# A hybrid attention and state-space step on eight cores: squares, h and dt of the next passes issued sooner, the softmax end reordered, and the state part on four PSUM banks

## The chip, the cores and the metric

The kernel runs on all 8 cores of one Trainium2 chip, every core with the same program and its own share of the tokens; the cores exchange nothing. A time is device microseconds of the slowest core. The engines are called as the profile calls them: PE is TensorE (matmul), DVE is VectorE, ACT is ScalarE, POOL is GpSimd, and SP is the queue that starts most transfers.

## What is computed

One layer of a streaming encoder, float32 throughout: a combined input projection feeds a windowed attention and a state-space branch with a causal convolution; both are gated, projected and merged.

```python
h = rmsnorm(x, norm_w)
q, k, v, z_a, xbc, z_b, dt_raw, g_a, g_b = jnp.split(h @ w_in, split_points(SPLITS), axis=-1)
q, k = rmsnorm(q, q_norm_w), rmsnorm(k, k_norm_w)       # per head of 64
attn = swa_prompt(q, k, v, rel_table, sinks)            # or swa_sample, with the cache
...
xbc = causal_conv(xpad, conv_w, conv_b)                 # 4 taps, then silu
xs, bm, cm = jnp.split(xbc, [D_SSD, D_SSD + N_GROUPS * D_STATE], axis=-1)
dt = jax.nn.softplus(dt_raw + dt_bias)
y, h_last = ssd_scan(xs, dt, -jnp.exp(a_log), bm, cm, h0)
y = rmsnorm((y + d_skip * xs) * jax.nn.silu(z_b), ssd_norm_w)
o_a = (attn * jax.nn.silu(z_a)) @ w_o_attn
merged = jax.nn.sigmoid(g_a) * o_a + jax.nn.sigmoid(g_b) * (y @ w_o_ssd)
x = x + merged @ w_out
```

In `ssd_scan` the scores `cm bm^T` times a decay weigh `x*dt` inside a chunk (here "intra"), `cm` times the carried state gives the rest ("inter"), and the state is decayed and added to.

## The kernel before, in words

**Work of a core.** 2048 prompt tokens and 64 sample tokens; each core owns 256 prompt tokens and 8 sample tokens (264 columns, `DENSE`). For the state, a core also runs the convolution of all earlier prompt tokens, again in every core: four **passes** over 4, 3, 4 and 3 tiles of 128 tokens (`PASS_TILES`), nearest tokens first. Pass 1 also takes the core's own columns.

**The stream.** `STREAM` lists the weight tiles (128 output channels, 512 KB each) in the order in which PE uses them: v, k, q, eight zb, then per pass B0, B1, x0 to x7 (pass 1 also C0 and C1), then za, ga/oa in turns, gb, ob, out. Four slots hold weights. SP loads tile i+4 once PE is through with tile i; ACT makes its high part (`high_w`, L741), DVE or POOL the low part (`low_w`, L1164 and L580), and `project` on PE multiplies 8 x 3 times per piece (L1667 to L1669). Every engine walks its own hand-written list; nothing but semaphores ties them.

**One convolution tile.** PE projects; ACT copies the pieces from PSUM (L838) and does the first tap (L852); in pass 1 POOL then saves three columns (`keep_tails`, L573 to L575); DVE does three taps (L1337); ACT applies silu (L861 to L864); PE transposes the tile one or two steps later (`turn`, L1843); DVE weighs x (`weigh_x`, L1351); PE multiplies it into the state (`make_state`, L1856). `turn` waits until `weigh_x` has emptied bank 3.

**h of the next pass.** While pass p runs, the squares of pass p+1 give its scale: for passes 2 to 4, POOL loads row tiles (`load_row`, L636, one buffer), ACT squares them (`square_row`, L745), POOL takes roots (`row_roots`) and spreads them over columns (`spread_pass`), PE broadcasts them (`mean`, L1696), ACT copies (`root`, L767), DVE scales (`scale`, L1201), ACT makes h's high part (`high_h`, L757), DVE its low part (`low_h`, L1210). `NEXT_LATER` shifts these steps within a pass.

**dt.** `project_dt` (L1799, L1800) needs the whole h of its pass; then `turn_dt`, `dt_bias`, `dt_exps` on ACT, `dt_tables` in two stages on DVE (L1285 to L1291, and L1294 to L1303), `cumulate` on PE (L1820, L1821), `dt_decays` on DVE (L1313 to L1322), `decay_exps`, `dt_weights`. The second `mean` of a pass waits for `dt_decays`, which still reads its bank 7. `DT_BEHIND` says behind which tile dt of a pass is projected; the other steps follow from it.

**Attention's end.** Five units u; per unit PE does `scores`, `turn_probs` (L1768), one zb tile and `attend` (L1781); ACT `exps` (L801, L803), `zb_copy` (L912), `copy_turned` (L812), `copy_attended` (L818). From zb2 on, all zb tiles but one and dt of pass 1 use bank 0, so each waits until ACT has copied the one before.

**The state part** runs beside the tiles za, ga, oa (`BESIDE_SSD`, step i is its tile i). Unit 0 has its steps start, turn, mix, first, second at i = 3, 4, 5, 7, 8, unit 1 at 9 to 14, and unit 2 (8 columns) start 15, turn 16, pick 17, mix 18, first 20, second 21. "first" and "second" are the two groups of 8 heads: `ssd_inter` (bank 6), `ssd_intra` (bank 5, and the product for the state in bank 7) on PE, `ssd_y` and `ssd_state` on DVE. Both groups share bank 6 and bank 5:

```python
if i:
    pe.wait_ge(S["s_y1"], i)       # ssd_inter: bank 6 read by ssd_y of the group before
if i:
    pe.wait_ge(S["s_y2"], i)       # ssd_intra: the same for bank 5
```

## Time and profile before

| | |
|---|---|
| runs shown | 661.44, 663.48 and 664.7 us, median 663.48 |
| the profiled execution | 661.01 us, span of its slowest core (core 0) 659.1 us |
| spans of the eight cores | 659.1, 657.1, 657.9, 651.0, 658.3, 650.5, 654.8, 647.5 us |
| mean granted clock of PE | 0.971 to 0.984 |
| busy, core 0 | PE 609.4 us (92%), DVE 438.7, ACT 355.0, POOL 75.4 |

The span is that of one core; 1.9 us lie around it, and the profiled execution is 2.5 us below the median. A row of a timeline gives start, duration, engine, line, operation, out<-in; in square brackets stand the idle time ahead of it and what ended it. The granted clock of a stretch is the mean of two levels, 1.2 and 2.4 GHz, written as a share of the higher.

### The profile page before, as it was taken

The page shows a single profiled execution, that of the slowest core. Times are in us where ns is not written, and L with a number is a line of the kernel's source. Part 1 is how long each engine was busy: PE and PEld are TensorE (multiplying, and loading weights), DVE is VectorE, ACT ScalarE, POOL GpSimd, SP SyncE. Part 2 cuts the span into 40 slices and gives each one's busy share as a digit, 9 for nine tenths or more (in the row PEclk, how much of TensorE's full clock was granted, in tenths as well). Part 3 has the DMA queues.
Part 4 walks back from the last instruction along what each step waited for, and adds up shares of the span by engine and source line. Part 5 has one row for each costly group of instructions (what it writes and reads, how often), then busy time and mean ns, then how long its engine had stood idle before and what let it go on. Part 6 is the DMA issues. An engine that isn't in the chain of part 4 may idle for free.

```text
span 659.1 us, 13144 instructions; the slowest of 8 cores (647.5 to 659.1 us)
## 1 busy us (share of the span) xinstructions
PE 609.4 (92%) x4508; PEld 583.2 (88%) x4508; DVE 438.7 (67%) x777; ACT 355.0 (54%) x643; POOL 75.4 (11%) x115
## 2 busy tenths in 40 slices
PE   6999988799999998798899999999997989998797
PEld 5898988689999997798799999899996989998797
DVE  3879888406655577669567885866798773555654
ACT  4568768625665463657265654585483543264431
POOL 0120034401031015000020002000021110000000
PEclk8999999899999999989899999999998998899799
DMA  8654561112322245212152134633341333349453
GB/s 223 190 164 139 173 219 65 66 40 98 121 96 96 97 118 172 99 65 96 33 173 85 65 96 120 174 103 105 124 151 65 129 112 113 106 129 268 140 166 125
DMA packets 30944, 81.07 MB, mean 123 GB/s; under 512 B 3232, under 2 KB 13344, under 8 KB 30880
## 3 DMA queue, kind: packets, MB, share of 16 engines
q1 hardware_dynamic: 27248, 67.60, 32.7%
q0 software_dynamic: 3632, 12.64, 6.5%
q8 instruction: 37, 0.61, 0.4%
q14 instruction: 27, 0.22, 0.1%
HBM read 77.23 MB, written 2.73 MB: 121 GB/s over the span
## 4 chain that ended last, share of the span: by engine, by line
PE 61%; DVE 16%; issue 8%; ACT 8%; DMA 6%; DVEq 1%; ACTq 0%; POOL 0%; SPq 0%; POOLq 0%
PE banks L1667 16%; PE banks L1668 15%; PE banks L1669 15%; DMA w_lo_f<-w_tiles 5%; DVE w_lo L1164 3%; DVE shared L1337 3%; PE banks L1856 3%; PE banks L1843 2%; DVE hp_f L1201 2%; ACT w_hi L741 1%; PE banks L1799 1%; PE banks L1800 1%; ACT shared L803 1%; DMA ho_hi_f<-x_t 1%; DVE shared L1252 1%
## 5 line engine op out<-in xcount | busy, mean ns | idle before, releaser
L1667 PE MATMUL banks<-hp,w_hi 128*128 128x258 f32 (+2 forms) x544 | 168.5, 310 | 4.3 <-DVE w_lo L1164 4.3
L1668 PE MATMUL banks<-hp,w_hi 128*128 128x258 f32 (+2 forms) x544 | 164.9, 303 | 0.0
L1337 DVE SCALAR_TENSOR_TENSOR shared<-shared,params_sb 128x385 f32<-128x385 f32 (+3 forms) x126 | 96.0, 762 | 103.4 <-POOL shared L575 53.7
L1669 PE MATMUL banks<-hp,w_lo 128*128 128x258 f32 (+2 forms) x544 | 164.8, 303 | 0.0
L741 ACT ACTIVATE w_hi<-w_lo_f 128x1024 fp32r<-128x1024 f32 x110 | 115.5, 1050 | 83.5 <-DMA w_lo_f<-w_tiles 83.4
L1164 DVE TENSOR_TENSOR w_lo<-w_lo_f,w_hi 128x1024 fp32r<-128x1024 f32 x103 | 126.9, 1233 | 49.7 <-ACT w_hi L741 48.6
L1667 PE MATMUL banks<-ho_hi,w_hi 128*128 128x264 f32 (+3 forms) x432 | 133.1, 308 | 6.1 <-ACT at_hi_f L912 3.5
L1668 PE MATMUL banks<-ho_lo,w_hi 128*128 128x264 f32 (+3 forms) x432 | 128.3, 297 | 0.0
L1669 PE MATMUL banks<-ho_hi,w_lo 128*128 128x264 f32 (+3 forms) x432 | 128.2, 297 | 0.0
L1667 PEld LDWEIGHTS banks<-hp,w_hi 128*128 128x128 f32 x544 | 104.7, 192 | 5.0 <-issue 4.6
L1668 PEld LDWEIGHTS banks<-hp,w_hi 128*128 128x128 f32 x544 | 104.5, 192 | 0.1
L1669 PEld LDWEIGHTS banks<-hp,w_lo 128*128 128x128 f32 x544 | 104.2, 192 | 0.0
L1667 PEld LDWEIGHTS banks<-ho_hi,w_hi 128*128 128x128 f32 x432 | 83.5, 193 | 9.7 <-issue 9.0
L1668 PEld LDWEIGHTS banks<-ho_lo,w_hi 128*128 128x128 f32 x432 | 83.6, 194 | 0.9 <-issue 0.5
L1669 PEld LDWEIGHTS banks<-ho_hi,w_lo 128*128 128x128 f32 x432 | 83.4, 193 | 0.0
L838 ACT ACTIVATE shared<-banks 128x258 f32<-128x258 f32 (+3 forms) x72 | 30.1, 420 | 77.9 <-PE banks L1669 77.8
L1667 PE MATMUL banks<-at_hi,w_hi 128*128 128x264 f32 x128 | 38.8, 303 | 2.2 <-DVE shared L1502 1.6
L852 ACT ACTIVATE shared<-shared,params_sb 128x385 f32<-128x385 f32 (+3 forms) x42 | 34.6, 823 | 8.4 <-ACT shared L838 7.2
L1668 PE MATMUL banks<-at_lo,w_hi 128*128 128x264 f32 x128 | 37.8, 295 | 0.0
L1669 PE MATMUL banks<-at_hi,w_lo 128*128 128x264 f32 x128 | 37.6, 294 | 0.0
L864 ACT ACTIVATE shared<-shared 128x512 f32<-128x512 f32 (+1 forms) x40 | 22.9, 572 | 19.4 <-DVE shared L1337 19.2
L1856 PE MATMUL banks<-shared 128*128 128x128 f32 x224 | 30.7, 277 | 0.0
(245 smaller groups left out, 892.6 us busy)
## 6 DMA issues: line engine op xcount, KB each, us to landing
w_lo_f<-w_tiles SPq DMA_DIRECT2D x110, 512.0 KB, 3.6
row_tile<-x_rows POOLq DMA_DIRECT2D x10, 512.0 KB, 3.8
hp_f<-x_t SPq DMA_DIRECT2D x2, 1032.0 KB, 12.6
hp_f<-x_t POOLq DMA_DIRECT2D x2, 1032.0 KB, 9.4
hp_f<-acs_dram POOLq DMA_DIRECT2D x2, 1024.0 KB, 11.1
hp_f<-x_t SPq DMA_DIRECT2D x2, 776.0 KB, 6.1
hp_f<-x_t POOLq DMA_DIRECT2D x2, 776.0 KB, 7.5
shared<-x_t SPq DMA_DIRECT2D x1, 1056.0 KB, 13.2
```

The source lines that it names most:

```text
L741: act.activation(w_hi[:, i % SLOTS, :, :], w_raw[:, i % SLOTS, :, :], ACT.Copy).then_inc(S["w_hi_ready"], 1)
L838: act.activation(pre[:, slot, at:at + n], bank_of(s)[:, 0:n], ACT.Copy).then_inc(S["act_emptied"], 1)
L852: act.activation(acc[:, i % 3, H0:at], pre[:, slot, H0:at], ACT.Identity, bias=conv_wb[:, c, TAPS:TAPS + 1], scale=conv_wb[:, c, H0:TAPS]) ...
L864: last = act.activation(acc[:, i % 3, LEAD:PASS_COLS[p]], acc[:, i % 3, LEAD:PASS_COLS[p]], ACT.Silu)
L1164: dve.tensor_tensor(w_lo[:, i % SLOTS, :, :], w_raw[:, i % SLOTS, :, :], w_hi[:, i % SLOTS, :, :].bitcast(FP32), ALU.subtract).then_inc(S[ ...
L1201: last = dve.scalar_tensor_tensor(h[:, k, :], x[:, k, :], params[:, A_NORM + k:A_NORM + k + 1], mean_place(b)[1], ALU.mult, ALU.mult)
L1337: ins = dve.scalar_tensor_tensor(acc[:, i % 3, H0:n], pre[:, slot, j:n - H0 + j], conv_wb[:, c, j:j + 1], acc[:, i % 3, H0:n], ALU.mult, A ...
L1667: pe.matmul(out, w_hi[:, w, k, :], hi[:, k, :], start=k == 0, stop=False)
L1668: pe.matmul(out, w_hi[:, w, k, :], lo[:, k, :], start=False, stop=False)
L1669: mm = pe.matmul(out, w_lo[:, w, k, :], hi[:, k, :], start=False, stop=k == KT - 1)
L1843: mm = pe.transpose(banks[:, 3, m * P:(m + 1) * P], acc[:, slot, LEAD + m * P:LEAD + (m + 1) * P], ident)
L1856: mm = pe.matmul(banks[:, 5 + i % 2, 0:P], b_tok[:, p % 2, m, g * P:(g + 1) * P], xw[:, i % 2, m, :], start=m == 0, stop=m == PASS_TILES[p ...
```

## The change

**Rows and h.** The squares of row 0 and row 1 are taken at the first tile of pass 1, and row j+2 at tile j (before: row j). POOL issues the load of row j+2 behind `keep_tails` of tile j. `NEXT_LATER` falls from 3 to 1 in pass 1 and from 0 to -1 in pass 2, so mean, root, scale, high and low of pass 2's h come two tiles sooner, those of pass 3's one. POOL takes the second roots, and spreads pass 3, behind C0 (before: C1, and the first tile of pass 2).

**dt.** dt of pass 2 is projected behind C0 (before: C1), and everything that follows from it one tile or more sooner. For passes 2 to 4 DVE does both stages of `dt_tables` in one tile.

**Softmax end.** ACT copies zb before the exponentials, takes pass 1's second `high_h` at u = 2, ahead of the last exponentials; dt's first piece is projected ahead of the last `turn_probs`.

**State part.** inter of the second group goes to bank 3, intra of the second group to bank 4, with waits on the x and b products that use them. DVE does `ssd_state` ahead of `ssd_y`. ACT does `x_mine_rows(0)` one step sooner. `pick_mine` is cut in two, and the intra products of unit 2 stand in the middle of a tile's 24 matmuls.

```diff
-DT_BEHIND = {("C", 1, 1) if p == 2 else t: p for t, p in DT_BEHIND.items()}
+DT_BEHIND = {("C", 0, 1) if p == 2 else t: p for t, p in DT_BEHIND.items()}
...
+    INTER, INTRA = (6, 3), (5, 4)
+    HALFWAY = {15 + 3: ("pick", OT), 15 + 6: ("first", OT), 15 + 7: ("second", OT)}
-    NEXT_LATER = {p: 3 if p == 1 else 0 for p in PASS_TILES}
+    NEXT_LATER = {1: 1, 2: -1, 3: 0, 4: 0}
... POOL
             load_row(0)
+            load_row(1)
...
-                    load_row(PASS_STEP[t] + 1)
-                    if PASS_STEP[t] == ROW_GROUPS[0]:
+                    load_row(PASS_STEP[t] + 2)
+                    if PASS_STEP[t] == ROW_GROUPS[0] - 2:
                         row_roots(0, ROW_GROUPS[0])
                         spread_pass(2)
-                    if t == ("C", 1, 1):
+                    if t == ("C", 0, 1):
                         row_roots(*ROW_GROUPS)
-                if 1 < t[2] < PASSES and PASS_STEP[t] == 0:
-                    spread_pass(t[2] + 1)
+                        spread_pass(3)
+                if t == ("B", 0, 3):
+                    spread_pass(4)
... ACT
             for u in range(UNITS):
-                copy_turned(u)
+                if u == UNITS - 1:
+                    copy_dt(1, [0])
+                if u != 3:
+                    copy_turned(u)
+                if ZB_BEFORE + 2 + u < KT:
+                    zb_copy(ZB_BEFORE + 2 + u)
+                if u == 2:
+                    high_h(second)
+                    copy_attended(2)
+                    copy_turned(3)
                 if u + 2 < UNITS:
                     exps(u + 2)
                 if ZB_BEFORE + 2 + u < KT:
-                    zb_copy(ZB_BEFORE + 2 + u)
                     high_w(AT["zb", ZB_BEFORE + 2 + u, 0] + AHEAD)
-                else:
-                    copy_dt(1, [0])
-                copy_attended(u)
-                if u == 2:
-                    high_h(second)
+                if u != 2:
+                    copy_attended(u)
...
-                if p == 1 and j < len(ROW_ORDER):
-                    square_row(j)
+                if p == 1 and j + 2 < len(ROW_ORDER):
+                    square_row(j + 2)
...
                     if kind == "start":
+                        if u == OT:
+                            x_mine_rows(0)
                         ssd_decays(u, 0)
... DVE
-                for stage in range(2):
-                    if i - stage in DT_TABLES:
-                        dt_tables(DT_TABLES[i - stage], stage)
+                if i in DT_TABLES:
+                    dt_tables(DT_TABLES[i], 0)
+                    if DT_TABLES[i] > 1:
+                        dt_tables(DT_TABLES[i], 1)
+                if i - 1 in DT_TABLES and DT_TABLES[i - 1] == 1:
+                    dt_tables(1, 1)
...
+                        ssd_state(u, g)
                         ssd_y(u, g)
-                        ssd_state(u, g)
... PE, ssd_inter and ssd_intra
-                if i:
-                    pe.wait_ge(S["s_y1"], i)
+                if g:
+                    pe.wait_ge(S["s_xdt"], i + 1)
+                elif u:
+                    pe.wait_ge(S["s_y1"], i - 1)
...
-                if i:
-                    pe.wait_ge(S["s_y2"], i)
+                if g:
+                    pe.wait_ge(S["s_b_kept"], u + 1)
+                elif u:
+                    pe.wait_ge(S["s_y2"], i - 1)
...
+                if u == UNITS - 1:
+                    project_dt(1, [0])
                 turn_probs(u)
...
+                if i in HALFWAY:
+                    project(t, source, ks=range(KT // 2))
+                    kind, u = HALFWAY[i]
+                    if kind == "pick":
+                        pick_mine(1)
+                    else:
+                        ssd_intra(u, ("first", "second").index(kind))
+                    project(t, source, ks=range(KT // 2, KT))
```

ACT in the softmax end, before, from unit 2's turned probabilities (L812) to those of unit 3; L801 and L803 are the last exponentials, L912 a zb copy, L757 pass 1's second high part of h:

```order
L812 ACTIVATE shared<-banks 128x1024
L801 ACTIVATE shared<-shared 16x8
L803 ACTIVATE shared<-shared 16x128 x8
L912 ACTIVATE at_hi_f<-banks 128x264
L741 ACTIVATE w_hi<-w_lo_f 128x1024
L818 ACTIVATE at_lo_f<-banks 128x8x64
L757 ACTIVATE hp<-hp_f 128x8x258
L812 ACTIVATE shared<-banks 128x1024
```

and after the change (its lines are 4 higher):

```order
L816 ACTIVATE shared<-banks 128x1024
L916 ACTIVATE at_hi_f<-banks 128x264
L761 ACTIVATE hp<-hp_f 128x8x258
L822 ACTIVATE at_lo_f<-banks 128x8x64
L816 ACTIVATE shared<-banks 128x1024
L805 ACTIVATE shared<-shared 16x8
L807 ACTIVATE shared<-shared 16x128 x8
L745 ACTIVATE w_hi<-w_lo_f 128x1024
```

The last exponentials moved from the front of this piece to behind the zb copy, the high part and unit 3's turned probabilities.

DVE over the first stages of pass 2, before (L1164 is a weight tile's low part, L1337 with 385 columns the taps of a pass 2 tile, here B1's and x0's; L1294 to L1303 are stage two of dt's tables; stage one stands ahead of L1362):

```order
L1164 TENSOR_TENSOR w_lo<-w_lo_f,w_hi 128x1024
L1337 SCALAR_TENSOR_TENSOR shared<-shared,params_sb 128x385 x3
L1294 SCALAR_TENSOR_TENSOR tables<-tables 128x48 x3
L1295 SCALAR_TENSOR_TENSOR tables<-tables 128x48
L1296 TENSOR_SCALAR tables<-tables 128x48
L1297 SCALAR_TENSOR_TENSOR tables<-tables 128x48
L1299 TENSOR_TENSOR tables<-tables,consts_sb 128x48
L1303 SCALAR_TENSOR_TENSOR tables<-tables,a_exp 128x48
L1164 TENSOR_TENSOR w_lo<-w_lo_f,w_hi 128x1024
L1337 SCALAR_TENSOR_TENSOR shared<-shared,params_sb 128x385 x3
```

and after (stage two is L1308 to L1317, stage one ends right ahead of it; L1178 is the low part, L1351 the taps of B0 and B1, L1376 the add to the state):

```order
L1308 SCALAR_TENSOR_TENSOR tables<-tables 128x48 x3
L1309 SCALAR_TENSOR_TENSOR tables<-tables 128x48
L1310 TENSOR_SCALAR tables<-tables 128x48
L1311 SCALAR_TENSOR_TENSOR tables<-tables 128x48
L1313 TENSOR_TENSOR tables<-tables,consts_sb 128x48
L1317 SCALAR_TENSOR_TENSOR tables<-tables,a_exp 128x48
L1376 COPY state<-banks 128x128
L1178 TENSOR_TENSOR w_lo<-w_lo_f,w_hi 128x1024
L1351 SCALAR_TENSOR_TENSOR shared<-shared,params_sb 128x385 x3
L1376 COPY state<-banks 128x128
L1178 TENSOR_TENSOR w_lo<-w_lo_f,w_hi 128x1024
L1351 SCALAR_TENSOR_TENSOR shared<-shared,params_sb 128x385 x3
```

Stage two moved from behind the taps of B1 to ahead of the taps of B0, and ahead of the low part of x0's weights.

ACT at the start of the state part's unit 2, before (L950 and L955 are `ssd_decays`, L741 a weight tile's high part, L935 `x_mine_rows`, L977 and L978 `ssd_rows`):

```order
L741 ACTIVATE w_hi<-w_lo_f 128x1024
L950 ACTIVATE shared<-hp_f,tables 64x8 x8
L955 ACTIVATE shared<-shared 64x8x8
L741 ACTIVATE w_hi<-w_lo_f 128x1024
L907 ACTIVATE shared<-banks 128x264
L935 ACTIVATE hp_f<-banks 64x512 x2
L977 ACTIVATE hp_f<-banks 64x256
L978 ACTIVATE hp_f<-banks 64x256
```

and after:

```order
L745 ACTIVATE w_hi<-w_lo_f 128x1024
L939 ACTIVATE hp_f<-banks 64x512
L954 ACTIVATE shared<-hp_f,tables 64x8 x8
L959 ACTIVATE shared<-shared 64x8x8
L745 ACTIVATE w_hi<-w_lo_f 128x1024
L911 ACTIVATE shared<-banks 128x264
L939 ACTIVATE hp_f<-banks 64x512
L981 ACTIVATE hp_f<-banks 64x256
L982 ACTIVATE hp_f<-banks 64x256
```

One of the two `x_mine_rows` moved ahead of the decays and of the next weight tile.

## Rows read from the trace of the kernel before

**Rows 1.** PE's waits over the span: engine, line, released by: total, times, longest us
```profile
PE banks L1667 <- ACT at_hi_f L912: 3.5, 2, 2.6
...
PE banks L1924 <- DVE shared L1445: 2.2, 1, 2.2
PE banks L1887 <- ACT hp_f L935: 1.8, 1, 1.8
PE banks L1946 <- DVE state L1461: 1.7, 1, 1.7
```

**Rows 2.** The same view, from 235 to 335 us (end of pass 1, pass 2)
```profile
PE banks L1843 <- DVE shared L1351: 4.9, 5, 1.4
PE banks L1799 <- DVE hp L1210: 4.2, 2, 2.5
PE banks L1820 <- DVE tables L1303: 4.2, 1, 4.2
```

**Rows 3.** Stretches: length, busy of PE, PEld, DVE, ACT, POOL; clock, DMA, GB/s
```profile
121.00:125.00 4.00, 3.87 (x19) 3.90 (x20) 0.67 (x1) 4.00 (x4) 2.39 (x1) 0.57 0.00 0
279.00:287.00 8.00, 8.00 (x32) 7.78 (x32) 5.07 (x13) 0.61 (x2) 0.00 (x0) 0.63 0.01 2
319.70:325.00 5.30, 5.26 (x34) 4.54 (x35) 3.25 (x6) 0.38 (x1) 0.00 (x0) 0.73 0.01 3
541.50:543.80 2.30, 2.30 (x22) 2.28 (x21) 1.56 (x2) 0.38 (x1) 0.00 (x0) 1.00 0.47 126
543.80:548.60 4.80, 4.80 (x28) 4.65 (x27) 1.23 (x1) 1.36 (x3) 0.00 (x0) 0.64 0.13 54
557.20:561.80 4.60, 4.60 (x27) 4.60 (x26) 3.98 (x9) 1.27 (x2) 0.00 (x0) 0.63 0.16 62
564.20:569.00 4.80, 4.80 (x27) 4.77 (x27) 2.81 (x8) 1.06 (x1) 0.05 (x1) 0.64 0.16 61
```

**Rows 4.** Timeline, ACT and PE at the softmax end
```profile
121.13 0.56 PE L1667 MATMUL banks<-ho_hi,w_hi 128*128 128x264 f32 x1 [2.56 <-ACT at_hi_f L912]
...
128.58 0.64 PE L1768 MATMUL banks<-consts_sb,shared 16*128 16x16 f32 x8 [1.25 <-DVE shared L1262]
...
122.32 1.91 ACT L757 ACTIVATE hp<-hp_f 128x2064 fp32r<-128x2064 f32 x1
```

**Rows 5.** Timeline, DVE in the first stages of pass 2
```profile
265.47 2.07 DVE L1337 SCALAR_TENSOR_TENSOR shared<-shared,params_sb 128x385 f32<-128x385 f32 x3 [4.98 <-ACT shared L852]
...
269.71 0.19 DVE L1285 TENSOR_SCALAR tables<-tables 128x48 f32<-128x48 f32 x1 [2.05 <-ACT tables L895]
...
275.83 0.52 DVE L1294 SCALAR_TENSOR_TENSOR tables<-tables 128x48 f32<-128x48 f32 x2
...
278.38 0.21 DVE L1303 SCALAR_TENSOR_TENSOR tables<-tables,a_exp 128x48 f32<-128x48 f32 x1
...
281.63 0.20 DVE L1313 COPY tables<-banks 128x48 f32<-128x48 f32 x1
...
283.68 0.21 DVE L1322 TENSOR_TENSOR tables<-tables,later 128x48 f32<-128x48 f32 x1
```

**Rows 6.** Timeline, ACT's first taps and POOL's save in pass 1; row_tile's transfers
```profile
188.16 1.09 ACT L852 ACTIVATE shared<-shared,params_sb 128x841 f32<-128x841 f32 x1 [0.20 <-ACT shared L838]
...
197.98 1.09 ACT L852 ACTIVATE shared<-shared,params_sb 128x841 f32<-128x841 f32 x1 [0.20 <-ACT shared L838]
...
189.38 0.19 POOL L573 COPY tails<-shared 128x3 f32<-128x3 f32 x1 [4.66 <-ACT shared L852]
...
DMA to landing us min/median/max: 3.7/3.8/4.1
```

**Rows 7.** Timeline, DVE in the state part
```profile
496.52 0.68 DVE L1445 TENSOR_TENSOR shared<-banks,shared 128x512 f32<-128x512 f32 x1
...
502.09 0.43 DVE L1384 TENSOR_TENSOR at_lo<-at_lo_f,at_hi 128x264 fp32r<-128x264 f32 x1
...
535.15 0.68 DVE L1404 TENSOR_TENSOR shared<-banks,tables 64x512 f32<-64x512 f32 x1 [0.31 <-DVE hp_f L1392]
```

More of the change, by code:

```diff
@@ L1075, in _ @@
                 p, j = t[2], PASS_STEP[t]
+                if i == 0:
+                    square_row(0)
                 if len(PIECES[t]) > 1:
                     copy_conv(t, [0])
+                if i == 0:
+                    square_row(1)
                 if i:
@@ L1126, in _ @@
                         if u == OT:
-                            x_mine_rows(0)
                             x_mine_rows(1)
@@ L1441, in ssd_y @@
                 x = x_own[:, :, u * P:(u + 1) * P] if u < OT else x_mine
-                v = [z[:, 0:BANK].rearrange("p (k n) -> p k n", n=P)[:, :, 0:n] for z in (banks[:, 6, :], banks[:, 5, :])]
+                v = [banks[:, b, 0:BANK].rearrange("p (k n) -> p k n", n=P)[:, :, 0:n] for b in (INTER[g], INTRA[g])]
                 dve.wait_ge(S["s_inter"], i + 1)
@@ L1864, in ssd_products @@
                     pe.wait_ge(S["s_gb_masked"], u)
+                    pe.wait_ge(S["s_y2"], 2 * u)
                 else:
@@ L1871, in ssd_products @@
                 else:
-                    pe.wait_ge(S["s_y2"], 2 * u)
                     for g in range(2):
@@ L1881, in ssd_turn_x @@
                 for g in halves:
+                    if u and not g:
+                        pe.wait_ge(S["s_y1"], 2 * u)
                     if u or g:
@@ L1888, in ssd_turn_x, with pick_mine @@
                     mm.then_inc(S["s_x_turned"], 1)
-            def pick_mine():
+            def pick_mine(part):
                 pe.wait_ge(S["s_rows"], 2)
                 pe.wait_ge(S["s_b_kept"], OT + 1)
-                pe.wait_ge(S["s_y1"], 2 * OT)
-                for k in range(KT):
+                pe.wait_ge(S["s_y1"], 2 * OT - 1)
+                for k in (range(5), range(5, KT))[part]:
                     pe.matmul(banks[:, 6, k * MINE:(k + 1) * MINE], x_rows[0:SAMPLE, k * P:(k + 1) * P], pick,
                               start=True, stop=True)
+                if not part:
+                    return
                 for g in range(2):
@@ L1920, in ssd_inter @@
                     pe.wait_ge(M["state_s_in"], 16)
-                if i:
-                    pe.wait_ge(S["s_y1"], i)
+                if g:
+                    pe.wait_ge(S["s_xdt"], i + 1)
+                elif u:
+                    pe.wait_ge(S["s_y1"], i - 1)
                 for k in range(4):
-                    mm = pe.matmul(banks[:, 6, k * P:k * P + n], st[:, (4 * g + k) * P:(4 * g + k + 1) * P], queries,
+                    mm = pe.matmul(banks[:, INTER[g], k * P:k * P + n], st[:, (4 * g + k) * P:(4 * g + k + 1) * P], queries,
                                    start=True, stop=True)
@@ L1936, in ssd_intra @@
                     f = (8 * g + h) * HEAD
-                    mm = pe.matmul(banks[o, 5, h // 2 * P:h // 2 * P + n], xdt[0:r, f:f + HEAD], mix[0:r, 8 * g + h, 0:n],
+                    mm = pe.matmul(banks[o, INTRA[g], h // 2 * P:h // 2 * P + n], xdt[0:r, f:f + HEAD], mix[0:r, 8 * g + h, 0:n],
                                    start=True, stop=True)
@@ L1987, in _ @@
                     project(("zb", ZB_BEFORE + 2 + u, 0))
-                else:
-                    project_dt(1, [0])
                 attend(u)
@@ L2015, in _ @@
                     pe.wait_ge(S["gated_lo"], KT)
-                project(t, (at_hi, at_lo) if t[0] == "oa" else None)
+                source = (at_hi, at_lo) if t[0] == "oa" else None
+                if i in HALFWAY:
[6 more added lines that the diff above has]
+                    project(t, source, ks=range(KT // 2, KT))
+                else:
+                    project(t, source)
                 if i == 0:
@@ L2033, in _ @@
                     if kind == "pick":
-                        pick_mine()
+                        pick_mine(0)
                     if kind == "mix" and u == OT:
@@ L2038, in _ @@
                         ssd_inter(u, 0)
-                        ssd_intra(u, 0)
+                        if u < OT:
+                            ssd_intra(u, 0)
                     if kind == "second":
                         ssd_inter(u, 1)
-                        ssd_intra(u, 1)
+                        if u < OT:
+                            ssd_intra(u, 1)
                     if kind == "mean":
```

## The prediction

> **What bounds the kernel now.** I read the waits of PE first, then the granted clock by stretches, then timelines around the longest waits. PE is busy 92% of the span and every core shows nearly the same waits, so what counts is the time in which PE waits and the time in which it runs at 1.2 instead of 2.4 GHz. In the softmax end PE waits twice for a zb copy, 3.5 us together, the longer one 2.56 us [rows 1, 4]. From the end of pass 1 to the end of pass 2 it waits 4.9 us for `weigh_x` (5 times), 4.2 for h's low part (2 times) and 4.2 for dt's tables (once), 13.3 us in all [rows 2]. In the state part it waits 2.2, 1.8 and 1.7 us [rows 1]. The clock comes on top: 0.57 over 4.0 us behind the 2.56 us wait, 0.63 over 8.0 us behind the dt wait, 0.73 over 5.3 us behind the last h wait, and three stretches of 0.63 or 0.64 over 4.6 to 4.8 us in unit 2 of the state part, one of them right behind 2.3 us of products with 8 columns, themselves at 1.00 [rows 3]; ahead of the other two stand the like. A stretch of length L at clock c loses at most L x (1 - c): 1.7, 3.0, 1.4, and three times 1.7 us. The sum below is against the profiled execution (661.0 us); the median of the runs is 2.5 us above it.
>
> **Softmax end.** On ACT the last exponentials stood ahead of the copy of zb6 that frees bank 0, and ahead of h's high part at 122.32 [rows 4]. Now both stand ahead of them. That takes 2.56 us of wait and the 1.7 us of slow clock behind it. The shorter zb wait (3.5 - 2.56 = 0.9) shrinks to some 0.2, since `attend` of the same unit still waits for ACT: 0.7 gained. The 1.25 us wait for the last probabilities [rows 4] is filled by dt's first piece; but that piece needs bank 0, which the copy of zb7 frees only behind the last exponentials and a weight tile's high part, so a wait of about the same length takes its place: 0. A new wait of 0.5 us stands at the last `attend`, now behind dt's copy. Gain 2.6 + 1.7 + 0.7 - 0.5 = **4.5 us**; bounds 2.5 (the clock falls all the same) and 5.5 (the new waits are none).
>
> **Pass 1.** PE has no wait here, so the moved steps (two tiles sooner, the same work) gain nothing and lie in idle time of DVE and ACT. What can cost is the row loads: the load of row j+2 is issued behind POOL's save of tile j and squared at the end of the same tile on ACT, where before a whole tile lay between. The save starts 0.13 us behind the first tap (188.16 + 1.09 to 189.38) and is 0.5 us long; the transfer takes 3.8 us [rows 6]. So the row is there about 4.8 us behind the tap, the square takes 1.2, and the copies, silu and the next tap 3.6: a cycle of 9.6 us on ACT against PE's 9.8 (197.98 - 188.16) [rows 6]. Hidden with 0.2 us to spare; cost 0, bounds 0 and 3 us (a transfer at the longest of its rows, 4.1, makes 0.1 us a tile; three banks hold back the rest). The same holds for POOL's roots and the spreading of pass 3, which now lie between the saves of C0 and C1.
>
> **Pass 1 to pass 2.** h is ready two tiles ahead of dt's projection, so both h waits (4.2) and the 1.4 us of slow clock go. One `weigh_x` wait (1.1) at C0 stays, since it is DVE's taps that are late there. dt's tables: DVE stood idle 4.98 us ahead of B0's taps at 265.47 and 2.05 us for the exponentials [rows 5]; stages one (269.71 to about 272.3, 2.6 us) and two (275.83 to 278.59, 2.3 us without its own gap) now fill that idle time, ahead of B0's taps. The sums of dt are then asked for one tile sooner and wait some 0.4 us instead of 4.2; x0's low part, which stands behind the tables on DVE, costs another 0.4. Who waits next: `mean` of pass 3 comes one tile sooner too, and its second block waits for `dt_decays` (281.63 to 283.89, 2.3 us [rows 5]), which stands behind B1's taps (2.07 us [rows 5]), which wait for ACT's first tap of B1. Walked through both queues, PE is through with x0 and its transpose some 3.3 us ahead of the decays' end. So 3.3 us of new wait at this `mean`, and I leave the 3.0 us of slow clock behind it in place: a wait of 2.56 us had the clock fall, one of 3.3 should too. Behind that DVE has scaling, low parts and taps without a gap in x3 to x6, and of the remaining `weigh_x` waits (4.9 - 1.1 - 0.7) some 1.9 stay. Before: 13.3 + 3.0 + 1.4 = 17.7. After: 1.1 + 0.8 + 3.3 + 3.0 + 1.9 = 10.1. Gain **7.6 us**; bounds 3 (the decays 2 us later, and the DVE queue passes it on) and 12 (decays in time, clock kept).
>
> **Passes 3 and 4.** The second stage (2.3 us) now stands ahead of the low part, the taps and the `weigh_x` that PE's next transpose waits for. PE had at most 1.5 us to spare at those two transposes, by the walk: 0.8 us lost in pass 3; in pass 4 the wait grows by 1.6 while the 0.8 for the tables goes, 0.8 lost. Together **-1.6 us**, bounds -3 and 0.
>
> **State part, units 0 and 1.** With bank 3 for inter and bank 4 for intra, the second group's inter no longer waits for `ssd_y` (2.2 [rows 1]), and `ssd_state` ahead of `ssd_y` on DVE frees bank 7 about at once (1.7 to 0.3). But the tile oa0 needs the last low part of the gated attention, at 502.09 on DVE [rows 7], and that stands behind the first group's `ssd_state` and `ssd_y` (from 496.52 [rows 7]) as before; only contention with POOL in it changes. PE arrives 3.9 us sooner and waits 3 us more: oa0 starts about 0.9 us sooner. **+0.9**, bounds 0 and 2. Unit 1 had no wait.
>
> **State part, unit 2.** PE's 1.8 us wait for `x_mine_rows` [rows 1] falls to 0.3, as this now ends right behind DVE's product at 535.15 [rows 7] (0.68 long) and 0.6 us of ACT. But ACT takes it ahead of `ssd_decays` and of the next weight tile's high part, which so come 2.3 us later; DVE's low part and the second half of x stand behind these, and `pick_mine` needs both rows. It then waits about 2.7 us, where it had no wait. The 1.7 us of slow clock behind the picks may go: left in, since the wait stands there now. With the later end of the pick spread over a tile, net **-0.7**, bounds -2.5 and +1.5.
> The other two products lie 0.95 us and 1.8 us apart by half a tile, where they were 2.5 us in one piece. The clock fell behind pieces of 2.3 us and more [rows 3], and no wait or piece below 1.8 us has a fall behind it, so I take both as gone: 2 x 1.7 = 3.4, less 0.4 for a wait for the state. **+3.0**, bounds 0 and 3.4.
>
> **The sum.** 4.5 + 0 + 7.6 - 1.6 + 0.9 - 0.7 + 3.0 = 13.7 us. From the profiled execution 661.0 - 13.7 = 647.3; from the median 663.5 - 13.7 = 649.8, and I predict **650 us**. Behind the state part (gb, ob, out) PE is fed by weight transfers that start when PE has used a slot, so the tail moves along with PE and takes nothing back.
>
> **Rivals.** (a) DVE becomes the bound from pass 2 on: decays, scaling and `weigh_x` pass the delay on, the clock falls twice, and passes 3 and 4 take the full 3 us. For it: DVE has 4.98 + 2.05 us of idle time there [rows 5] and the change uses it all; against it: nothing is added to DVE. Gain 4.5 + 3 - 3 + 2 = 6.5: 657 us. (b) More falls away than I took: decays in time for `mean`, the clock kept there and behind the pick. Gain 5 + 12 - 1 + 1 + 1 + 3 = 21 at most, near 18: 645.5 us. (c) Slower: ACT starves for rows in pass 1. The place is `square_row` at the end of tiles 0 to 7. The price is the row's landing time over 4.0 us, once per tile, less 1.2 us in the last four, whose PE cycle is 11 us. It decides when that eats 13.7 + 3.3 us: (17 + 4.8) / 8 = 2.7, so from 6.7 us to landing; at 7 us it gives 8 x 3.0 - 4.8 = 19 us, 663.5 - 13.7 + 19 = 669. Against it: ten transfers, none over 4.1 us [rows 6]. By the Trainium skill ("SBUF — State Buffer", section "SBUF: two separate sides") a transfer that GpSimd issues cannot get its descriptors written while VectorE runs an operation that takes both shared ports, and the loads now go out just as DVE begins its taps. An estimate by its figures, 620 ns alone and 3100 ns overlapped, puts the landing at 6.3 us and the result near the point of no gain. The rows do not bear that out: such loads went out beside DVE's work before too, and the spread is 3.7 to 4.1 us [rows 6]. (d) The steps do not move in time, as each still waits for the same late input: 663 us. The order shows that they do move, and the idle time is there.
>
> **Chances.** The forecast with its own range, 647 to 655: 0.60. (a) 0.18, (b) 0.13, (c) 0.04, (d) 0.05. The range 644.5 to 659 takes in (a) and (b) and holds about 0.85 less what the unknown bounds add; I call it 8 in 10. Within 0.5% (about what a measurement of this kernel can tell from no change) is 660.2 to 666.8: (d) and the far end of (a), 0.08. Slower: 0.05. Faster: 0.87.
>
> **What would show it.** Right: no wait for a zb copy over 0.5 us and no clock below 1.00 near 121 us; no wait for h's low part (L1210); one wait of about 3 us at `mean` of pass 3's second block, released by `dt_decays`, in place of that for L1303; slow clock behind it; oa0 waiting about 3 us for L1384; a wait near 2.7 us at the pick; clock 1.00 behind both products of unit 2. Wrong: idle time of ACT for row_tile that shows up as PE waits in pass 1, `weigh_x` waits in pass 2 above 5 us, or the clock low behind pieces under 2 us.

## The result, and the profile after

The changed kernel takes 657.0 us at the median of 19 runs, the kernel before 664.0 in 19 runs beside it. The ratio is **0.987**, 95% interval 0.984 to 0.989; it leaves out the runs in which a whole die ran slower, which the medians hold. Gains in us are worked out here as one minus the ratio, times 663.5, the median of the kernel before: 8.8 us less (7.2 to 10.4). Forecast: 13.7 us less. The profiled execution takes 653.7 us; its slowest core is core 7 with 651.8 us (before: core 0 with 659.1).

PE's waits on core 7 after the change (engine, line, released by: total, times, longest us):

```profile
PE banks L1860 <- DVE shared L1365: 8.1, 8, 2.4
...
PE banks L1684 <- DVE at_lo L1398: 3.9, 1, 3.9
PE banks L1713 <- DVE tables L1336: 3.6, 1, 3.6
...
PE banks L1914 <- ACT hp_f L982: 2.6, 1, 2.6
...
PE banks L1816 <- ACT at_hi_f L916: 1.3, 1, 1.3
```

All four new waits were forecast, with their sizes: oa0 on the last low part of the gated attention (3.9, forecast 3), `mean` on `dt_decays` (3.6, forecast 3.3), the pick (2.6, forecast 2.7), dt's first piece on bank 0 (1.3, about 1.25). The waits of [rows 1] and [rows 2] for zb, h, tables, `ssd_y` and `ssd_state` are gone or below 1.3 us. So the missing 5 to 8 us (13.7 forecast, 8.8 by the ratio, 5.7 by the stages below) are for the most part not in a wait that was overlooked. The granted clock has them. Four stretches of core 7 around the pick, before the change (length; busy of PE, PEld, DVE, ACT, POOL; clock, DMA, GB/s):

```profile
535.00:541.00 6.00, 4.30 (x37) 4.12 (x36) 4.76 (x13) 2.65 (x6) 1.79 (x2) 1.00 0.42 140
541.00:545.00 4.00, 4.00 (x34) 3.84 (x34) 1.56 (x2) 1.68 (x6) 0.32 (x1) 1.00 0.32 109
545.00:549.00 4.00, 4.00 (x35) 3.84 (x35) 1.52 (x4) 1.84 (x4) 0.00 (x0) 1.00 0.17 39
549.00:554.00 5.00, 5.00 (x45) 5.00 (x43) 1.70 (x4) 1.06 (x1) 0.00 (x0) 1.00 0.52 202
```

and after it:

```profile
535.00:541.00 6.00, 4.54 (x22) 4.51 (x22) 1.56 (x2) 2.21 (x5) 1.03 (x1) 0.66 0.23 85
541.00:545.00 4.00, 4.00 (x19) 3.78 (x18) 0.06 (x1) 1.25 (x3) 0.00 (x0) 0.50 0.00 0
545.00:549.00 4.00, 4.00 (x27) 3.74 (x27) 1.69 (x4) 0.79 (x3) 0.00 (x0) 0.73 0.34 101
549.00:554.00 5.00, 5.00 (x44) 5.00 (x43) 1.57 (x2) 1.16 (x2) 0.00 (x0) 1.00 0.42 132
```

Before, core 7 had no slow clock behind the pick; core 0 had 0.64 over 4.8 us [rows 3]. After, the clock falls to 1.2 GHz (0.50) behind the pick's wait: 6 x 0.34 + 4 x 0.50 + 4 x 0.27 = 5.1 us on core 7, and about 1.7 on core 0 (0.57 over 4 us). Six of the eight cores lose 5.1 us there, core 2 loses 3.4 and core 0 1.7. Over the whole stage from unit 1 to the y mean the slow clock took between 0 (core 7) and 6.8 us before, 3.4 at the median of the cores, and takes 5.1 at the median after.

For every stage I took the time between two points of PE's work, from the traces, as the median of all eight cores (us). Each column is one profiled execution. The last five columns are experiments told below.

| stage | before | after | softmax | rows, h, dt | state | x_mine back | all six |
|---|---|---|---|---|---|---|---|
| first scores to end of pass 1's dt | 53.5 | 49.3 | 49.1 | 58.7 | 59.0 | 50.2 | 49.5 |
| to pass 1's state of x0 | 60.3 | 61.0 | 60.3 | 61.0 | 60.3 | 61.0 | 61.0 |
| to pass 2's | 100.5 | 95.0 | 100.3 | 95.0 | 100.3 | 95.0 | 94.6 |
| to pass 3's | 73.1 | 70.7 | 73.9 | 70.7 | 73.8 | 70.7 | 69.8 |
| to pass 4's | 66.9 | 68.6 | 66.9 | 68.6 | 66.9 | 67.8 | 66.9 |
| to unit 0's first inter | 50.8 | 50.7 | 50.8 | 50.9 | 50.8 | 50.7 | 50.7 |
| to unit 1's first inter | 30.4 | 30.9 | 30.9 | 31.0 | 31.5 | 30.9 | 28.2 |
| to the y mean | 52.7 | 56.1 | 52.6 | 51.9 | 53.5 | 50.1 | 49.2 |
| to PE's last | 76.6 | 76.6 | 76.6 | 77.1 | 75.8 | 75.4 | 74.6 |
| scores to PE's last | 566.0 | 560.3 | 561.0 | 565.2 | 572.8 | 552.3 | 544.7 |

### The profile page after: what moved, and what is told of

It reads as the page before. It is cut to its first block, busy times and chain, and to the rows that moved or that the text cites. A ratio compares the mean times of both kernels' runs of the same rounds, so it can differ in the third digit from the quotient of the medians.

```text
span 651.8 us, 13156 instructions; the slowest of 8 cores (643.5 to 651.8 us)
## 1 busy us (share of the span) xinstructions
PE 606.1 (93%) x4508; PEld 579.6 (89%) x4508; DVE 439.9 (67%) x777; ACT 354.1 (54%) x643; POOL 73.4 (11%) x115
## 4 chain that ended last, share of the span: by engine, by line
PE 57%; DVE 17%; issue 10%; ACT 9%; DMA 6%; DVEq 1%; ACTq 0%; POOL 0%; SPq 0%; POOLq 0%
PE banks L1684 15%; PE banks L1686 14%; PE banks L1685 14%; DMA w_lo_f<-w_tiles 5%; DVE w_lo L1178 3%; DVE shared L1351 3%; PE banks L1873 3%; ACT w_hi L745 2%; PE banks L1860 2%; DVE hp_f L1215 2%; PE banks L1816 1%; PE banks L1817 1%; DMA ho_hi_f<-x_t 1%; ACT shared L807 1%; DVE shared L1365 1%
## 5 line engine op out<-in xcount | busy, mean ns | idle before, releaser
L1351 DVE SCALAR_TENSOR_TENSOR shared<-shared,params_sb 128x385 f32<-128x385 f32 (+3 forms) x126 | 96.0, 762 | 99.3 <-POOL shared L577 55.5
L1178 DVE TENSOR_TENSOR w_lo<-w_lo_f,w_hi 128x1024 fp32r<-128x1024 f32 x103 | 126.7, 1230 | 49.0 <-ACT w_hi L745 46.3
L842 ACT ACTIVATE shared<-banks 128x258 f32<-128x258 f32 (+3 forms) x72 | 29.8, 419 | 55.9 <-PE banks L1686 55.9
L1684 PEld LDWEIGHTS banks<-at_hi,w_hi 128*128 128x128 f32 x128 | 24.9, 194 | 7.5 <-issue 7.5
## 6 DMA issues: line engine op xcount, KB each, us to landing
hp_f<-x_t SPq DMA_DIRECT2D x2, 1032.0 KB, 13.4
```

Of the source, the lines that this page charges most:

```text
L842: act.activation(pre[:, slot, at:at + n], bank_of(s)[:, 0:n], ACT.Copy).then_inc(S["act_emptied"], 1)
L1178: dve.tensor_tensor(w_lo[:, i % SLOTS, :, :], w_raw[:, i % SLOTS, :, :], w_hi[:, i % SLOTS, :, :].bitcast(FP32), ALU.subtract).then_inc(S[ ...
L1351: ins = dve.scalar_tensor_tensor(acc[:, i % 3, H0:n], pre[:, slot, j:n - H0 + j], conv_wb[:, c, j:j + 1], acc[:, i % 3, H0:n], ALU.mult, A ...
L1684: pe.matmul(out, w_hi[:, w, k, :], hi[:, k, :], start=k == 0, stop=False)
```

## The parts alone

Each of these is the kernel before with one part of the change's diff. The parts share no line; `square_row(0)` and `(1)` go with the rows.

**Softmax end alone.**

> The kernel before with the softmax end of the change alone. The forecast gave this part 4.5 us (bounds 2.5 to 5.5), so a ratio of 0.9932. Between the first scores and the end of dt of pass 1 the changed kernel is 4.2 us shorter than the one before (median of eight cores, 49.3 against 53.5 us). If the parts add up, the gain here is near 4.2 us, ratio 0.994. Rival: what pass 1 then waits for (its rows of x and h) takes part of it back, under 2 us gained, ratio above 0.997.

Ratio 0.990 (0.986 to 0.994).

**Rows, h and dt alone.**

> The kernel before with rows, h and dt of the change alone, the two stages of the dt tables in one tile included. Forecast: 7.6 - 1.6 = 6.0 us gained, ratio 0.991. By the stages of the two traces (x0 of pass 1 to x0 of pass 3: 3.4 + 2.1 + 2.4 us shorter; x0 to x7 of pass 3: 2.0 longer) it should be about 6, ratio 0.991. Rival: part of those stages' gain comes from the softmax end handing h of pass 1 over sooner, then 3 us or less, ratio above 0.995.

Ratio 0.990 (0.986 to 0.993), near the 0.991 expected.

**State part alone.**

> The kernel before with the state part of the change alone. Forecast: 0.9 - 0.7 + 3.0 = 3.2 us gained, ratio 0.995. Theory now: the forecast read the clock loss of unit 2 off core 0, where it was large (granted clock 0.79 and 0.74 in two stretches of the state part); core 7 had 1.00 in the same stretches and nothing to win there, while the new wait of 2.6 us at the pick makes the clock fall to 0.50 behind it. From the first inter product to the y mean the changed kernel takes 86.9 us at the median of eight cores and the one before 83.2. So this kernel should be 3 to 4 us slower than before, ratio 1.004 to 1.006, with the waits for at_lo (3.9 us) and at the pick (2.6 us) in it.

Ratio 1.006 (1.003 to 1.008): slower, by 2.3 to 5.3 us, where the forecast had 3.2 us gained. Its trace has both waits, 3.9 us for the last low part (here L1387) and 2.6 at the pick (core 5). By stages the state part costs less here, 85.2 us from unit 0's first inter to the y mean against 83.1 before and 86.9 in the changed kernel: the slow clock behind the pick takes 1.7 us on five cores and 5.1 on three. The product of the three ratios is 0.985, against 0.987 for the whole, so the parts add up within their intervals. The softmax end by ratio gained 6.6 us (4 to 9), by stage 4.2 to 4.4; the table shows why. In these two other kernels, with the old softmax end, it takes 58 us and more on most cores, not 53.5. DVE and POOL in such a kernel (rows, h, dt alone, core 0):

```profile
129.53 2.35 POOL L580 TENSOR_TENSOR w_lo<-w_lo_f,w_hi 128x1024 fp32r<-128x1024 f32 x1 [2.02 <-ACT w_hi L743]
129.60 2.29 DVE L1266 TENSOR_TENSOR shared<-shared 16x8 f32<-16x8 f32 x1
...
132.00 0.19 DVE L1267 RECIPROCAL shared<-shared 16x8 f32<-16x8 f32 x1
132.30 1.21 DVE L1268 TENSOR_TENSOR shared<-shared 16x1024 f32<-16x1024 f32 x1
```

and the same place in the profile before (core 0):

```profile
126.56 0.15 DVE L1260 TENSOR_TENSOR shared<-shared 16x8 f32<-16x8 f32 x1
126.81 0.19 DVE L1261 RECIPROCAL shared<-shared 16x8 f32<-16x8 f32 x1
127.10 1.22 DVE L1262 TENSOR_TENSOR shared<-shared 16x1024 f32<-16x1024 f32 x1
127.39 3.17 POOL L580 TENSOR_TENSOR w_lo<-w_lo_f,w_hi 128x1024 fp32r<-128x1024 f32 x1 [2.93 <-ACT w_hi L741]
```

A sum of 16x8 numbers takes 0.15 us, or 2.29 where POOL began its low part 0.07 us sooner; it ends as POOL ends. The wait of 1.25 us for the last probabilities [rows 4] becomes 3.79, and the clock behind it falls to 0.50. Eleven of the sixteen core records of these two kernels have it, none of the eight before, and none of the 88 of the eleven kernels with the new order. The Trainium skill ("SBUF — State Buffer", section "SBUF: two separate sides") says that VectorE and GpSimd share one pair of ports as an exclusive lock, held for a whole instruction by whoever starts first, where the VectorE instruction has two inputs in SBUF and the GpSimd one reads SBUF. Both do here, and the trace agrees: 2.29 us, to the end of POOL's low part.

## The state part, taken apart

**The copy of the x rows back** (changed kernel, one step undone):

```diff
                     if kind == "start":
-                        if u == OT:
-                            x_mine_rows(0)
                         ssd_decays(u, 0)
                     if kind == "turn":
                         if u == OT:
+                            x_mine_rows(0)
                             x_mine_rows(1)
```

> The changed kernel with one step undone: the first copy of unit 2's x rows stands again behind the step of the turned x on ACT, as before. By the forecast its move is worth 1.5 us at the turned x and costs 2.7 at the pick. Theory: with the copy back, PE waits 1.7 us at the turned x (0.7 now) and not at the pick (2.6 now), and the clock stays at 1.00 on most cores: 1.6 us plus 2 to 4.5 us gained on the changed kernel, ratio to before 0.977 to 0.982. Rival (the wait is not the cause of the low clock): 1.6 us at most, ratio 0.984.

Ratio 0.977 (0.973 to 0.980), 6 to 7 us below the changed kernel. Core 7, PE's waits in the state part, and its stretches over and behind the pick:

```profile
PE banks L1683 <- DVE at_lo L1397: 3.9, 1, 3.9
PE banks L1905 <- ACT hp_f L939: 1.3, 1, 1.3
...
PE banks L1913 <- ACT hp_f L982: 0.3, 1, 0.3
```

```profile
536.00:540.00 4.00, 4.00 (x33) 3.84 (x33) 1.26 (x2) 0.56 (x3) 0.00 (x0) 1.00 0.34 121
540.00:544.00 4.00, 4.00 (x35) 3.84 (x34) 1.65 (x4) 1.47 (x4) 0.00 (x0) 1.00 0.39 131
544.00:549.00 5.00, 5.00 (x44) 4.98 (x42) 1.75 (x3) 2.39 (x3) 1.04 (x1) 1.00 0.54 150
```

The stage from unit 1 to the y mean falls from 56.1 to 50.1 us. So the moved copy costs 6.0 us, and the rest of unit 2's part gains 52.7 - 50.1 = 2.6. That the wait brings the clock down is shown by all kernels here: where PE waits 2.6 us ahead of the pick (changed kernel, state part alone, low part sooner, tables split), all 32 core records have a slow stretch behind it that takes 1.7 to 6.8 us; where the wait is gone and the products are spread (this kernel, the pick sooner, three edits, all six), none of 32 has one.

**The pick sooner.** In the trace after, the second x product (L1418, at 534.31 us) stands on DVE behind a weight's low part, that behind ACT's high part, and that behind the decays:

```profile
530.13 1.64 ACT L954 ACTIVATE shared<-hp_f,tables 64x8 f32<-64x8 f32 x8
...
532.02 1.04 ACT L745 ACTIVATE w_hi<-w_lo_f 128x1024 fp32r<-128x1024 f32 x1
...
533.17 1.23 DVE L1178 TENSOR_TENSOR w_lo<-w_lo_f,w_hi 128x1024 fp32r<-128x1024 f32 x1 [1.66 <-ACT w_hi L745]
534.31 0.68 DVE L1418 TENSOR_TENSOR shared<-banks,tables 64x512 f32<-64x512 f32 x1
...
536.46 1.87 PE L1914 MATMUL banks<-consts_sb,hp_f 64*128 64x8 f32 x10 [2.58 <-ACT hp_f L982]
```

```diff
+                if i == 16:
+                    ssd_x(OT, [1])
                 low_w(AT[t] + AHEAD)
...
-                    if kind == "turn":
+                    if kind == "turn" and u < OT:
                         ssd_x(u, [1])
... pick_mine
-                pe.wait_ge(S["s_b_kept"], OT + 1)
+                if part:
+                    pe.wait_ge(S["s_b_kept"], OT + 1)
```

> The changed kernel, with DVE's second x product of unit 2 ahead of the weight tile's low part at step 16 (that low part waits 1.7 us for ACT's high part, and the x product stands behind it), and with the first half of the pick no longer behind the copy of the b rows, which it does not read. Now PE waits 2.6 us at the pick, then runs 4 us (core 0) to 9 us (core 7) at a granted clock of 0.50 to 0.69. Theory: the rows are there at 534.0 instead of 536.4 us with PE ready at 533.9, so the wait falls below 0.5 us, the clock stays at 1.00, and 2.3 + 2 to 4.5 us are gained, ratio to before 0.9867 - 0.007 to 0.010 = 0.977 to 0.980. Rival: the clock falls because of the small products of the pick themselves; then only 2.3 us, ratio 0.983.

Ratio 0.974 (0.970 to 0.978), at or a little below the 0.977 to 0.980 expected. The same products, now behind a wait of 0.20 us, have no slow clock behind them (core 7):

```profile
530.00:534.00 4.00, 3.80 (x33) 3.62 (x31) 2.84 (x8) 3.91 (x15) 1.33 (x2) 1.00 0.44 131
534.00:538.00 4.00, 4.00 (x33) 3.82 (x33) 1.56 (x2) 1.17 (x4) 0.00 (x0) 1.00 0.41 137
538.00:543.00 5.00, 5.00 (x43) 4.84 (x42) 1.65 (x4) 1.78 (x5) 0.00 (x0) 1.00 0.29 105
```

The rival, that the small products alone bring the clock down, falls for the spread form. The stage is 49.2 us, 49.2 to 49.8 over the cores, where the kernel before spread from 49.3 (core 7) to 55.7.

**The last low part sooner.** `low_at(KT - 1)` moves on DVE from step 8 to step 7, between unit 0's first `ssd_state` and `ssd_y`:

```diff
-                if t == ("ga", 0, 0):
-                    low_at(KT - 1)
...
                         ssd_state(u, g)
+                        if u == 0 and g == 0:
+                            low_at(KT - 1)
                         ssd_y(u, g)
```

> The changed kernel, with DVE's last low part of the gated attention (the one that PE waits 3.9 us for at oa 0) taken out of its place behind ssd_y of unit 0's first group and put ahead of it. The source is there at 489.9 us, DVE comes to it at 495.6, PE is free at 492.4. Theory: the wait goes whole, and with it the slow stretch behind it (7 us at a granted clock of 0.76, 1.7 us): 3.9 + 1.7 = 5.6 us off the changed kernel, ratio to before 0.9867 - 0.0085 = 0.978. Rival: the wait is only handed on to unit 1's products, which need ssd_y of unit 0's second group, and at most 1.5 us are gained, ratio 0.984 or more.

Ratio 0.980 (0.976 to 0.984). The wait of 3.9 us is gone, but another took its place, on core 0:

```profile
PE banks L1887 <- DVE shared L1462: 2.8, 1, 2.8
PE banks L1914 <- ACT hp_f L982: 2.6, 1, 2.6
```

L1887 is unit 1's first product, which the change made wait for bank 4 (`s_y2`). By stage, unit 0's first inter to unit 1's gains 1.1 us (30.9 to 29.8): the rival was nearer. The ratio's interval does not tell it apart from 1.5 or 5.6 us; the stage does.

## The dt tables

`dt_tables` of passes 3 and 4 in two tiles again, of pass 2 in one:

> The changed kernel with the two stages of the dt tables of passes 3 and 4 in two tiles again, as before; pass 2 keeps both in one. The forecast put 0.8 us on each of the two passes for the joint stages. In the traces x0 to x7 of pass 3 is 2.0 us longer after the change, pass 4 the same within 0.1. Theory: 1.5 to 2 us gained in pass 3, none in pass 4, ratio to before 0.984. Rival: the 2.0 us of pass 3 come from h of pass 4 and its mean, not from the tables; then the ratio stays at 0.987.

Ratio 0.980 (0.976 to 0.984); the stages to pass 3's and to pass 4's x0 fall from 70.7 to 69.8 and from 68.6 to 66.9. So the joint stages cost 0.9 + 1.7 = 2.6 us, more than the 1.5 to 2 of the theory, in two places instead of one. The 1.7 is a mean of two forms: the changed kernel takes 67.8 us to pass 4's on four cores and 69.4 on the four whose clock falls once there.

## Towards a faster kernel

**Three edits together**: the last low part sooner, the pick sooner, the tables split.

> The changed kernel with three edits together: the last low part of the gated attention ahead of ssd_y, the pick's rows sooner on DVE, and the tables of passes 3 and 4 in two tiles. If the three causes are separate, their gains add: 5.6 + 5 + 1.5 = 12 us, ratio to before 0.969. If the waits are handed on from one to the next, less than 6 us, ratio 0.978 or more.

Ratio 0.967 (0.963 to 0.971); 551.9 us from the scores to PE's last, 8.4 below the changed kernel. By the ratio 13.2 us are gone from the changed kernel, where 12 were expected if the causes are separate. By stages, those ahead of the tail keep 10.6 us of gain, but the tail, from the y mean to PE's last, takes 79.8 us instead of 76.6. A weight comes late in it. On core 0, ACT in the tail:

```profile
595.05 1.06 ACT L745 ACTIVATE w_hi<-w_lo_f 128x1024 fp32r<-128x1024 f32 x1 [7.03 <-DMA w_lo_f<-w_tiles]
```

**The residual's x in four transfers**, behind ob 2 to ob 5, each with its two rows of tiles (`y_out[:, k:k + 2, :]`), and DVE waiting for all four:

> The kernel with the three edits together (ratio to before 0.967), and in it the residual's x (1056 KB, one transfer that lands in 13 us) in four transfers of 264 KB behind ob 2 to ob 5 instead of one behind ob 2. In its trace seven of eight cores wait 0.6 to 4.4 us for a weight's low part some 38 us behind the y mean; the weight transfer that was issued 3.8 us behind x lands after 11 us where the median is 4.3. Cores 2 and 3, with 0.6 us and none, take 74.7 us from the y mean to the end, the others 79.2 to 81.1. Theory: with the transfer in pieces no weight comes late, all cores take about 75 us, and 4 to 5 us go: ratio 0.960. Rival: the late weight comes of the state's stores or of what the other cores move at that time, and nothing changes: 0.967.

Ratio 0.965 (0.961 to 0.969). By ratio not told apart from 0.967; by stage the tail falls from 79.8 to 75.8 us, its longest core from 81.1 to 78.0, and no core has a wait above 1 us there for a weight. The tail is better read by its longest core than by the median, as the late weight is older than these edits. In the profile before it takes 73.8 to 81.3 us, and the longest is core 0, the slowest of that profile, whose PE waits there for a weight's low part (total, times, longest):

```profile
PE banks L1667 <- DVE w_lo L1164: 5.7, 3, 3.4
```

In each of the twelve kernels with the one transfer the longest core takes 79.0 to 84.5 us; in the two with four pieces, this one and all six edits, 78.0 and 75.1.

This kernel and the next two hold something that the others do not: in all their core records the granted clock stands evenly at 0.81 over stretches of 4 to 15 us, neither of the two levels that all other stretches are made of. On core 0 of this one:

```profile
574.00:588.00 14.00, 13.06 (x95) 12.69 (x94) 8.97 (x16) 7.32 (x13) 0.00 (x0) 0.81 0.98 258
595.00:609.00 14.00, 14.00 (x106) 14.00 (x105) 11.47 (x21) 7.08 (x10) 0.00 (x0) 0.81 0.52 165
```

Its cause is open. It weighs on the tails of these three, 5.7 us on this core, so they may understate what their edits gain.

**A weight's low part behind unit 0's state step** (`low_w` at step 8 after `ssd_y`):

> The three edits together, and in them DVE's low part of a weight tile at step 8 behind the state step of unit 0's second group instead of ahead of it. With the wait for at_lo gone, PE waits 2.8 us at the products of unit 1 for ssd_y of that group: the wait on bank 4 that the change added. That low part (1.23 us) stands ahead of it. Theory: the wait falls to 1.5 us and the gain is 1.3 us plus at most 1 us of clock, ratio 0.967 - 0.002 to 0.004 = 0.963 to 0.965. Rival: the low part of the weight is then late for its own tile and takes it back, 0.967.

Ratio 0.966 (0.962 to 0.970), which tells neither theory nor rival. The wait at unit 1's products is 1.7 instead of 2.8 us, the stage 28.2 instead of 29.8: the theory's size, by stage.

**dt's decays ahead of the taps**:

```diff
                 p, j = t[2], PASS_STEP[t]
+                if DT_SUMS.get(i) == 2:
+                    dt_decays(2)
                 taps(t)
...
-                if i in DT_SUMS:
+                if i in DT_SUMS and DT_SUMS[i] != 2:
                     dt_decays(DT_SUMS[i])
```

> The three edits together, and in them dt_decays of pass 2 ahead of the taps of its tile on DVE instead of behind them. PE waits 3.6 us at the mean of pass 3's second block for it (the 3.3 us of the forecast), and the granted clock behind is 0.74 in 6 us, which is 1.6 us (the forecast had 3.0). The sums are there at 265.8, DVE is free at 270.3, the taps end at 273.0 and the decays at 275.2. Theory: the decays end near 272.6, the wait falls to 1 us, and 2.6 + 1 to 1.6 us are gained, ratio 0.967 - 0.005 = 0.962. Rival: DVE is what bounds this stretch (the taps, now 2.3 us later, then hold ACT's silu and the turns back), and the stage from x7 of pass 1 to x0 of pass 2 keeps its 31.4 us: ratio 0.967.

Ratio 0.967 (0.963 to 0.972), no gain that a ratio shows. The wait moved (core 0):

```profile
PE banks L1864 <- DVE shared L1365: 6.7, 8, 1.3
...
PE banks L1864 <- ACT shared L877: 2.0, 2, 1.8
```

The wait at `mean` falls from 3.6 to 0.9 us, and the transposes behind it wait 2.0 us for ACT (none before) and 1.3 us more for DVE; the stage falls by 0.4 us. The rival holds: in this stretch DVE and ACT bound PE, and the 3.6 us were only where it showed.

**All six edits:**

> All edits that shortened a stage, together: the changed kernel, the low part of the gated attention ahead of ssd_y, the pick's rows sooner, the tables of passes 3 and 4 in two tiles, the residual's x in four transfers, the weight's low part at step 8 behind unit 0's state step, and dt_decays of pass 2 ahead of the taps. By stages, against the three edits together: the tail 79.8 to 75.9 us at the median of eight cores (3.9), the stage from unit 0's second inter product to unit 1's first 23.9 to 22.4 (1.5), the stage from pass 1 to pass 2 31.4 to 30.9 (0.5). If all of it holds: 5.9 us less than 0.967, so 0.958. If the tail's wait comes back with the new phase, 0.963.

Ratio **0.960** (0.955 to 0.964), 638.9 us at the median: 27 us faster than the kernel before, 18 us than the changed one. The spans of all cores lie between 631.4 and 636.5 us, with a mean clock of 0.994 or more. Its tail takes 74.6 us. Much of the gain is clock: the slow clock took 14.7 us of a core's span before (mean over the cores of span times one minus mean clock) and takes 2.6 here, 12 of the 21.3 us that lie between 566.0 and 544.7. The ratio's interval holds both the 0.958 and the 0.963 expected; the tail speaks for the first.

## Why the forecast was right, and where not

The time of 657.0 lies in the range, but not in the forecast's own, 647 to 655; by the ratio it is 654.7 (0.987 x 663.5), at the very end of that. The direction and every new wait were right; the sum was too large by 5 us, and by 8 if the stages are taken. Step by step, stages against terms:

- **Softmax end**, 4.5: measured 4.2. Right, though the clock still falls behind the wait for bank 0 on three of the cores (1.7 us each, near 130 us). Not foreseen: the new order also avoids a lock between DVE and POOL that costs the old one 5 us in some executions, which is the likely reason that ratios show more than the stages (8.8 against 5.7). For the runs of the kernel before this is inferred, since its own profile fell into the other form. The spans bear it out: the mean over the eight cores is 654.5 us in that profile and 657.3 at the median of the twelve other executions that the ratios of the parts rest on, 2.8 more; in the changed kernel the profile, 648.0, is like the others, 648.6.
- **Pass 1 rows**, 0: measured -0.7 at its start. ACT stood idle 21.3 us for seven rows, each 3.6 to 4.5 us to landing, and PE did not wait. Rival (c) did not happen, nor did the 6.3 us to landing estimated there.
- **Pass 1 to pass 2**, 7.6: measured 5.5 + 3.3 = 8.8, the 3.3 being 73.1 to 69.8, without pass 3's tables. Right. The sizing of the slow clock behind `mean` at 3.0 was high: 0.74 over 6 us on core 0, 1.6 us.
- **Passes 3, 4**, -1.6: measured -2.6 (the tables split). Within the bounds, 1.0 too small a cost.
- **Units 0, 1**, +0.9: measured -0.5. The wait at oa0 is 3.9, not 3, and 0.76 of the clock over 7 us behind it, 1.7 us, was left out; before, half of the cores had a slow stretch in this stage.
- **Unit 2's other products**, +3.0: measured 2.6 once the pick is mended. Right in sum, though not on every core: core 7 had nothing to gain there.
- **Unit 2's pick**, -0.7, bounds -2.5 and +1.5: measured **-6.0**. This is the step that failed. The wait itself was forecast at 2.7 and came at 2.6. The 1.5 us set against it at the turned x are 1.3 on core 0 (1.8 to 0.5) and 1.0 on core 7, though undoing the move costs only 0.6 of it (1.3 against 0.7). The term's own sum is loose, too: 1.5 - 2.7 is -1.2, and the 0.5 that makes it -0.7 has no working. What was missed is the clock: I left 1.7 us of slow clock in the place before and after, as core 0 has it. Core 7 had none before, and a wait of 2.6 us right ahead of small products costs it, and five other cores, 5.1 us of clock. Behind the longer waits at oa0 (3.9) and `mean` (3.6) it cost 1.7 on most. At `mean` the forecast did count the clock behind a new wait of that length; here it took it as paid already. A second error lies under it: core 0's 5.1 us of slow clock in unit 2 stood for all cores, where their median was 3.4.

The sum by stages is 4.2 - 0.7 + 8.8 - 2.6 - 0.5 - 6.0 + 2.6 = 5.8 us, as the 566.0 - 560.3 of the table. Rival (a) named DVE in passes 2 and 3 as the bound and gave 657: its number came true by luck, its mechanism only in part (the decays, 1 us of tables). The missing time sat in the state part. The term on the tail ("takes nothing back") held at the median, 76.6 and 76.6, but its reason did not: weight transfers come late on some cores before and after (73.8 to 81.3 and 75.0 to 79.0 us). In the medians of the later kernels it takes up to 3.4 us back, with a shorter state part (79.7 with the pick sooner) and without (80.0 with the tables split).

## What to carry to other kernels

Price a new wait with the clock behind it, above all ahead of small products, and read a clock loss on all cores before counting it as a gain: the slowest core is slow in part because it has more of such losses than the others. Where a step is moved ahead on one queue, follow what is pushed back through the others to its reader: here two instructions on ACT and two on DVE, and 6 us. A stage table over all cores tells 1 us where a ratio with an interval of 0.4% does not, save in a stage that differs by more from core to core, as the tail does here.

## What the runs showed of the hardware

A DVE sum of 16x8 took 2.29 us instead of 0.15, as it started 0.07 us after a POOL operation of 2.35 us. It made one stage take 53 or 59 us from core to core of one execution, and moving the exponentials ended that. A weight transfer of 512 KB, median 3.7 us to landing, took up to 10.9 us in the tail of the kernel with three edits (core 0), where the 1056 KB of the residual were under way (13.4 us); in four pieces these took 5.8 us each, and PE waited at most 1.1 us for a weight there. Identical products (16 of 8 columns, then 4) had the clock at 1.00 behind them on core 7 and at 0.64 on core 0 in the same execution of the kernel before; spread over half a tile they had 1.00 on all cores unless PE waited 2.6 us ahead of them, and then a slow stretch on every core. Why one core fell and another did not is open.
